# A hybrid diffusion trunk step on one core: output projections tile by tile, each tile's norm, turn and router scores beside the next tile

## The chip, the cores and the metric

The kernel runs on one core of a Trainium2 chip. The metric is the device time of one execution in microseconds. Everything is computed in float32.

## The reference, cut to what matters

There are 384 tokens of width 1024: 128 context tokens (tile 0) and 256 latent tokens (tiles 1 and 2), each tile being 128 tokens. Two layers share one form; only the mixer differs.

```python
# for each layer l (0: GLA + RWKV-7 heads; 1: latent attention + differential attention)
shift, scale, gate, shift2, scale2, gate2 = silu(cond) @ w_mod[l] + b_mod[l]
h = rms_norm(x, g0) * (1 + scale) + shift
x = x + gate * (mixer(h @ w_in) @ w_out)          # output projection, 1024 -> 1024
h = rms_norm(x, g1) * (1 + scale2) + shift2
x = x + gate2 * moe(h)                            # router scores, top 2 of 16 experts
```

The conditioning differs between context (tile 0) and latent tokens (tiles 1 and 2). In `moe`, the scores are `sigmoid(h @ w_router)`, two experts of one group are chosen for each token, and the two results are added with normalised weights.

## The kernel before

The program is written by hand for each engine. Every engine has its own block of code and waits on counters: `tick(engine, name)` counts an instruction and records its name, and `when(name)` is the value of the counter that another engine waits for. So the order on each engine is the order of the text, and there is no scheduler. Waits between stages are `end(engine, stage)` and `meet(...)`: the one records an engine's count at the end of a stage, the other waits for it.

**Memory.** `x` holds the three token tiles, `hT` the turned (transposed) activations as eight blocks of 128 features by 384 tokens, `ring` three slots of 2 MB for weights, and `arena` everything else, laid out anew for each stage. `PB` is PSUM with eight banks of 512 columns. `tok` is two work buffers in the arena; `tokm` is the first, and `xn`, the scaled rows of the norm, is two tiles laid over it. `gatev` holds the gates as full rows, so that they can be multiplied into a projection. They come from a column form: VectorE writes four diagonal matrices (`diagonals`, L1711), TensorE multiplies them by a matrix of ones (`spread_gates`, L647) into banks 4 and 5, and VectorE copies the result (`gate_rows`, L1720).

**Output projection.** TensorE waits until all three tiles' turned mixer results (`mT`) are copied, then runs `project` (L665): for each half of 512 output columns, for each of the three tiles, eight matmuls (one for each 128 features) into banks 0 to 3 in turn. After each half it spreads four gates, so `spread_gates(l, 0)` stands between the halves and `spread_gates(l, 1)` behind both. VectorE's `residual` (L1933) writes the diagonals, copies the gate rows, and for each block multiplies the bank by the gate and adds it to `x`; in the middle it writes the second diagonals over the first, and at its end it copies the second gate rows. Then come the ends of the stage `mixer{l}` on the three engines.

**Norm, router.** After that the norm starts for all tiles together. ScalarE squares each tile with a sum (`squares`, L1347), VectorE makes the variance, ScalarE one root for three tiles, VectorE the reciprocal and the scaled rows (`scaled`). TensorE turns a tile by eight transposes into banks 6 and 7 (`norm`, L654), and `modulated` applies scale and shift on the way to `hT`: VectorE (L1743) takes bank 6, ScalarE (L1353) bank 7. Then `router` (L978) on TensorE computes the scores of all three tiles, 128x16 for each, into one bank, turns the modulated tokens back into rows (`htok`, 24 transposes, which ScalarE copies), and computes the places of the tokens in the experts' lists. ScalarE's sigmoid and VectorE's `route` (L1951) make from it the rows for the dispatch.

**Experts.** SP loads the three weight matrices of each expert. Expert 0 goes to the ring as soon as the output projection has read its last weights, expert 1 to the arena once the stage `mixer{l}` has ended on all engines, and the others after the routing. POOL loads the routing constants (`cmoe`) after the same stage, scatters the token rows to DRAM (`dispatched`), and reads them back for each expert. After the last expert POOL gathers two result rows for each token into `yg`, a semaphore for each tile (`combined{t}`). The end of `experts(l)` on ScalarE multiplies each tile's first result by its weight (`chosen0`), and the end of `experts(l)` on VectorE (L2070) adds the second, multiplies by the gate and adds to `x` (`x_moe`). This is the combination.

**Layer 1** starts with the same norm (`norm(1, 0)`) for all tiles, then `project` for the input projection, four chunks of up to 512 columns by three tiles, whose results both ScalarE and VectorE copy (`copies`). SP asks for the first three chunks when the last gather has landed. POOL loads layer 1's small tables after the end of `moe0`.

## Time and profile before

| what | us |
|---|---|
| median of 3 runs | 1790.35 (1785.69 to 1791.0) |
| the profiled execution | 1788.06 |
| its span in the profile | 1786.40 |
| TensorE matmul busy | 1368.5 (77%) |
| TensorE weight load busy | 928.3 (52%) |
| VectorE busy | 548.5 (31%) |
| ScalarE busy | 319.3 (18%) |
| GpSimd busy | 167.0 (9%) |

The profile comes from one execution, and its own time lies 1.66 us above its span, for what comes before the first and after the last instruction. Busy time says how long an engine had something running, not that it was needed. A float32 matmul stands as two rows, so a product of 24 matmuls is listed as x48. The granted clock (PEclk) is given as a share of TensorE's full 2.4 GHz; 0.50 means 1.2 GHz. In a timeline, the bracket at the end of a row is the idle time ahead of it on its engine and what ended that. Helper functions issue nearly all instructions, so line numbers are those of helpers (L619 every matmul, L622 every transpose, L1323 every ScalarE function, L1679 to L1698 VectorE's), and a stage is found by its tiles and its time.

### The profile page before, as it was taken

What the parts mean: (1) busy time and instruction counts of PE and PEld (TensorE: products, weight loads), DVE (VectorE), ACT (ScalarE), POOL (GpSimd) and SP (SyncE); (2) the same over time, 40 slices, a digit from 0 to 9 for tenths busy, and PEclk for the clock granted to TensorE, in tenths of its full rate; (3) what the DMA queues carried; (4) which work ended last, traced back from release to release, by engine and by line L of the source; (5) the groups of instructions that cost most, each with busy time, mean ns of one, the idle gap of its engine ahead of it and who ended that gap; (6) DMA issues with size and microseconds to landing.
All of it is one profiled execution on the core that took longest, in us unless ns stands there. A gap on an engine that the chain in (4) does not pass through costs nothing.

```text
span 1786.4 us, 38606 instructions
## 1 busy us (share of the span) xinstructions
PE 1368.5 (77%) x16696; PEld 928.3 (52%) x16696; DVE 548.5 (31%) x1209; ACT 319.3 (18%) x661; POOL 167.0 (9%) x242
## 2 busy tenths in 40 slices
PE   4977869989896697399877739766788857997783
PEld 1447734467785244399544414333465346984441
DVE  1234323134453433311110140265565450110112
ACT  2132211142222002100000030222353020000001
POOL 1012300023331000100000030010000001000001
PEclk8999879999998686699998959877688957999997
DMA  9565153310002706289999772224100255999995
GB/s 385 227 210 154 31 214 142 141 49 3 3 3 79 297 22 290 97 303 404 389 395 399 287 265 94 94 108 159 77 1 1 99 215 186 369 395 401 385 419 200
DMA packets 42712, 356.99 MB, mean 200 GB/s; under 512 B 5755, under 2 KB 10699, under 8 KB 24272
## 3 DMA queue, kind: packets, MB, share of 16 engines
q1 hardware_dynamic: 21456, 302.11, 42.8%
q0 software_dynamic: 9312, 30.85, 5.2%
q10 hardware_dynamic: 11808, 22.03, 3.9%
q8 instruction: 108, 1.77, 0.4%
q14 instruction: 28, 0.23, 0.0%
HBM read 323.95 MB, written 31.01 MB: 199 GB/s over the span
## 4 chain that ended last, share of the span: by engine, by line
PE 61%; DMA 19%; DVE 11%; issue 4%; ACT 4%; POOL 1%; SPq 1%; ACTq 0%; DVEq 0%; POOLq 0%
PE PB L619 55%; DMA arena<-in_w_moe 13%; DVE arena L1679 6%; PE PB L622 5%; DMA ring<-in_w_mod 3%; ACT arena L1323 2%; DVE small L1692 1%; DVE arena L1686 1%; DVE hT L1682 1%; DMA arena<-expert_out,rows_i 1%; POOL dispatched L562 1%; DMA arena<-in_rw_g 0%; DMA dispatched<-arena,rows_i 0%; ACT L1323 0%; DVE arena L1683 0%
## 5 line engine op out<-in xcount | busy, mean ns | idle before, releaser
L619 PE MATMUL PB<-arena 64*64 64x64 f32 (+6 forms) x9378 | 488.8, 300 | 88.5 <-DMA arena<-in_w_moe 38.5
L619 PEld LDWEIGHTS PB<-arena 64*64 64x64 f32 (+3 forms) x9378 | 379.9, 132 | 178.4 <-issue 72.7
L619 PE MATMUL PB<-ring,hT 128*128 128x512 f32 (+1 forms) x720 | 316.0, 600 | 7.2 <-DVE hT L1682 2.6
L622 PE MATMUL PB<-cst,arena 128*128 128x128 f32 (+2 forms) x790 | 136.5, 316 | 186.3 <-DVE arena L1683 63.2
L619 PE MATMUL PB<-ring,arena 128*32 128x256 f32 (+2 forms) x3648 | 218.7, 396 | 31.7 <-DMA ring<-in_w_moe 30.2
L619 PEld LDWEIGHTS PB<-ring,hT 128*128 128x128 f32 x720 | 140.4, 197 | 177.1 <-issue 171.4
L622 PEld LDWEIGHTS PB<-cst,arena 128*128 128x128 f32 (+2 forms) x790 | 101.6, 166 | 233.5 <-issue 110.6
L619 PEld LDWEIGHTS PB<-ring,arena 128*32 128x32 f32 x3648 | 159.0, 114 | 83.5 <-DMA ring<-in_w_moe 36.9
L1323 ACT ACTIVATE arena<-PB 128x256 f32<-128x256 f32 (+4 forms) x207 | 95.5, 461 | 494.8 <-PE PB L619 453.8
L2057 DVE TENSOR_TENSOR arena<-arena,PB 128x256 f32<-128x256 f32 (+1 forms) x32 | 15.1, 471 | 363.8 <-ACT arena L1501 363.8
L1689 DVE COPY arena<-PB 128x512 f32<-128x512 f32 (+6 forms) x81 | 45.4, 560 | 180.8 <-PE PB L619 169.5
L619 PE MATMUL PB<-ring,scT 128*32 128x512 f32 x384 | 62.5, 788 | 42.9 <-DMA ring<-in_w_mod 42.9
L1679 DVE TENSOR_TENSOR arena<-arena,PB 128x256 f32<-128x256 f32 (+1 forms) x117 | 51.7, 442 | 123.7 <-PE PB L619 119.8
L472 POOL TENSOR_TENSOR arena<-arena,cst 128x256 f32<-128x256 f32 x72 | 48.5, 695 | 348.9 <-DVE arena L1679 308.4
L1501 ACT ACTIVATE arena<-PB 128x256 f32<-128x256 f32 (+1 forms) x32 | 13.6, 424 | 364.4 <-PE PB L619 364.4
L1679 DVE TENSOR_TENSOR arena<-arena 128x512 f32<-128x512 f32 (+7 forms) x124 | 70.4, 568 | 19.9 <-DMA arena<-in_rw_g 9.2
L619 PEld LDWEIGHTS PB<-cst,gate 128*128 128x128 f32 x192 | 34.2, 267 | 40.8 <-issue 36.0
L2068 DVE COPY arena<-PB 128x256 f32<-128x256 f32 (+1 forms) x32 | 15.2, 475 | 117.6 <-PE PB L619 117.6
L619 PEld LDWEIGHTS PB<-ring,scT 128*32 128x32 f32 x384 | 12.3, 132 | 73.9 <-issue 36.8
L619 PE MATMUL PB<-cst,gate 128*128 128x2 f32 x192 | 34.2, 303 | 19.5 <-DVE modT L1679 17.9
L1323 ACT ACT_TABLE_LOAD x29 | 37.2, 1283 | 40.7 <-PE PB L619 23.0
L619 PE MATMUL PB<-arena,cst 128*128 128x512 f32 x80 | 40.9, 622 | 4.3 <-ACT arena L1323 2.7
(139 smaller groups left out, 906.0 us busy)
## 6 DMA issues: line engine op xcount, KB each, us to landing
ring<-in_w_moe SPq DMA_DIRECT2D x48, 2048.0 KB, 15.4
arena<-in_w_moe SPq DMA_DIRECT2D x48, 2048.0 KB, 18.3
ring<-in_w_mod SPq DMA_DIRECT2D x24, 2048.0 KB, 8.0
ring<-in_w_mix SPq DMA_DIRECT2D x22, 2048.0 KB, 8.0
dispatched<-gate ACTq DMA_DIRECT2D x1, 8320.0 KB, 39.3
arena<-dispatched POOLq DMA_DIRECT2D x20, 256.0 KB, 9.3
arena<-dispatched POOLq DMA_DIRECT2D x12, 384.0 KB, 4.1
expert_out<-gate ACTq DMA_DIRECT2D x1, 3456.0 KB, 15.6
```

Source lines behind the costliest of these rows:

```text
L472: nc.gpsimd.tensor_tensor(out, a, b, ALU.mult).then_inc(*tick("pool", *name))
L562: pool.indirect_dma_start(Xd, bass.IndirectOffsetOnAxis(ap=rows_i[:, 3 * ch + t:3 * ch + t + 1], axis=0), htok[:, t, :], None).then_inc(se ...
L619: return nc.tensor.matmul(out, lhsT, rhs, start=start, stop=stop, **k)
L622: return nc.tensor.transpose(out, in_, ident[0:n, 0:n])
L1323: step(nc.scalar.activation(out, in_, f, **k), *name)
L1679: step(V.tensor_tensor(out, a, b, op), *name)
L1682: step(V.tensor_scalar(out, a, s1, s2, op0, op1) if op1 is not None else V.tensor_scalar(out, a, s1, None, op0), *name)
L1686: step(V.scalar_tensor_tensor(out=out, in0=a, scalar=s, in1=b, op0=op0, op1=op1), *name)
L1689: step(V.tensor_copy(out, a), *name)
L1692: step(V.tensor_reduce(out, a, AX.X, op), *name)
L2057: V.tensor_tensor(hid[:, b, 0:n], sil[:, b, 0:n], PB[:, 4 + b, 0:n], ALU.mult).then_inc(L["S"]["hid"], 1)
L2068: V.tensor_copy(yb[:, b, n:2 * n], PB[:, 7, 0:n]).then_inc(L["S"]["y_v"], 1)
```

## The change

The output projection goes tile by tile: for each tile both halves, a block (`block_of`) at a time. Between blocks TensorE turns the tile before (`norm` for one tile) and computes its scores (`scores`), and the first gates are spread after the very first block. It waits for the turned result of one tile at a time. VectorE's `residual` follows the same order, and after each tile makes its variance, its reciprocal and its scaled rows (`norm_rows`); ScalarE squares and takes the root tile by tile (`square`) with its squares in a buffer of their own (`sqb`). The copies of the gate rows are now ScalarE's. The second diagonals have their own buffer (`diag[1]`) and are written after the first tile; the second gates are spread at the start of `router`, ahead of the turn of the tokens, into banks 6 and 7. The router's scores go to bank 5 instead of bank 0. On VectorE the stage `mixer{l}` ends after the last addition, on ScalarE after the first gate rows, on TensorE after the scores of the tile before the last.

In the combination of layer 0, tile 0 is squared, scaled and turned as soon as it is combined, and the modulation of a tile stands in VectorE's queue behind the combination of the next. `in_projection` starts with tile 0 of the first chunk and turns the next tile after five of the block's eight matmuls. All work of the reference is kept.

```diff
+        diag = [t.rearrange("p a n -> p (a n)").rearrange("p (a n) -> p a n", n=512) for t in tok]
+        sqb = arena[:, 22352:22352 + D]
+        order = [(0, 1, 2), (0, 1, 2)]
...
             def spread_gates(l, s):
                 for n in range(4):
+                    bank = 4 + 2 * s + n % 2
                     pe.wait_ge(*when("diag", l, s, n))
-                    claim(4 + n % 2, "gate", l, s, n)
-                    mm(PB[:, 4 + n % 2, :], C("ones"), tokm[:, n, :]).then_inc(*tick("pe", "spread", l, s, n))
+                    claim(bank, "gate", l, s, n)
+                    mm(PB[:, bank, :], C("ones"), diag[s][:, n, :]).then_inc(*tick("pe", "spread", l, s, n))
+
+            def block_of(name, n, t, w, ncol, bank, middle=None):
+                claim(bank, *name, "evac", n, t)
+                for k in range(KD):
+                    ins = mm(PB[:, bank, 0:ncol], hTv[:, k, t * P:(t + 1) * P], w[:, k, 0:ncol], k == 0, k == KD - 1)
+                    if k == KD // 2 and middle:
+                        middle()
+                ins.then_inc(*tick("pe", *name, "p", n, t))
+
+            def in_projection():
+                norm(1, 0, (0,))
+                for n in range(4):
+                    w = chunk_landed("oin", n)
+                    for t in range(TILES):
+                        if n == 0:
+                            for b in range(2):
+                                pe.wait_ge(*when("hT", 1, 0, t, b))
+                        block_of(("oin",), n, t, w, min(512, ODD - 512 * n), (TILES * n + t) % 4,
+                                 (lambda: norm(1, 0, (t + 1,))) if n == 0 and t + 1 < TILES else None)
+                    seen[("oin", n)] = ("pe", count["pe"])
+
+            def out_projection(l):
+                pe.wait_ge(sem("ld_router"), 32)
+                w = [chunk_landed("outp", l, n) for n in range(2)]
+                for j, t in enumerate(order[l]):
+                    for b in range(2):
+                        pe.wait_ge(*when("mT", l, t, b))
+                    for n in range(2):
+                        block_of(("outp", l), n, t, w[n], 512, (2 * j + n) % 4)
+                        seen[("outp", l, n)] = ("pe", count["pe"])
+                        if j == 0 and n == 0:
+                            spread_gates(l, 0)
+                        if j and n == 0:
+                            norm(l, 1, (order[l][j - 1],))
+                        if j and n == 1:
+                            scores(l, order[l][j - 1])
...
             def router(l):
-                pe.wait_ge(sem("ld_router"), 32)
-                for t in range(TILES):
-                    for b in range(2):
-                        pe.wait_ge(*when("hT", l, 1, t, b))
-                claim(0, "scores", l)
...
+                spread_gates(l, 1)
...
-                project(("outp", l), (0, 1, 2), 2, D, lambda n: spread_gates(l, n))
+                out_projection(l)
                 end("pe", f"mixer{l}")
-                norm(l, 1)
+                norm(l, 1, order[l][2:])
+                scores(l, order[l][2])
                 router(l)
...
+            def square(l, s, t, *ready):
+                act.wait_ge(*when(*ready))
+                fn(sqb, xv[:, t, :], ACT.Square, "sq", l, s, t, accum_out=small[:, t:t + 1])
+                act.wait_ge(*when("var", "norm", l, s, t))
+                fn(small[:, t:t + 1], small[:, t:t + 1], ACT.Sqrt, "root", "norm", l, s, t)
...
+                gate_rows(l, 0)
                 end("act", f"mixer{l}")
-                norm(l, 1)
+                for t in order[l]:
+                    square(l, 1, t, "x_mid", l, t)
+                    modulated(l, 1, (t,))
...
+                gate_rows(l, 1)
...
+                chosen(l, 0)
+                chosen(l, 1)
+                if l == 0:
+                    square(1, 0, 0, "x_moe", 0, 0)
+                chosen(l, 2)
                 end("act", f"moe{l}")
+                if l == 0:
+                    modulated(1, 0, (0,))
+                    for t in (1, 2):
+                        square(1, 0, t, "x_moe", 0, t)
+                        modulated(1, 0, (t,))
...
+            def norm_rows(l, s, t, j):
+                v = small[:, t:t + 1]
+                dve.wait_ge(*when("sq", l, s, t))
+                ts(v, v, 1.0 / D, EPS, ALU.mult, ALU.add, "var", "norm", l, s, t)
+                dve.wait_ge(*when("root", "norm", l, s, t))
+                step(V.reciprocal(v, v))
+                if s:
+                    dve.wait_ge(*when("spread", l, 0, 3))
+                if j == 2:
+                    dve.wait_ge(*when("xnT", l, s, order[l][0] if s else 0, 1))
+                ts(xn[:, j % 2, :], xv[:, t, :], v, None, ALU.mult, None, "xn", l, s, t)
...
             def residual(l):
                 diagonals(l, 0)
-                gate_rows(l, 0)
-                for n in range(2):
-                    for t in range(TILES):
+                for j, t in enumerate(order[l]):
+                    cond = 0 if t == 0 else 1
+                    for n in range(2):
                         dve.wait_ge(*when("outp", l, "p", n, t))
...
+                        tt(xs, xs, gated, ALU.add, *(("x_mid", l, t) if n else ()))
+                        if j and n == 0:
+                            modulated(l, 1, (order[l][j - 1],))
+                    if j == 2:
+                        end("dve", f"mixer{l}")
+                    norm_rows(l, 1, t, j)
+                    if j == 0:
                         diagonals(l, 1)
-                gate_rows(l, 1)
+                modulated(l, 1, order[l][2:])
...
                 experts(l)
-                end("dve", f"moe{l}")
+                for t in range(TILES):
+                    combine(l, t)
+                    if t == 2:
+                        end("dve", f"moe{l}")
+                    if l == 0:
+                        if t:
+                            modulated(1, 0, (t - 1,))
+                        norm_rows(1, 0, t, t)
+                if l == 0:
+                    modulated(1, 0, (2,))
```

## Rows read from the trace of the kernel before

**Rows 1.** Page of the profile, the chain that ended last, by engine
```profile
PE 61%; DMA 19%; DVE 11%; issue 4%; ACT 4%; POOL 1%; SPq 1%; ACTq 0%; DVEq 0%; POOLq 0%
```

**Rows 2.** Chain in order of time, layer 1: start us, length us, engine, tile
```profile
1369.91 24.46 PE PB L619 x52
...
1440.10 10.41 PE PB L619 x48
```

**Rows 3.** Timeline, layer 0, output projection: start us, length us, engine, operation
```profile
628.56 1.95 PE L622 MATMUL PB<-cst,arena 128*128 128x128 f32 x8
...
631.66 23.22 PE L619 MATMUL PB<-ring,hT 128*128 128x512 f32 x48 [1.16 <-DVE hT L1689]
...
658.50 20.76 PE L619 MATMUL PB<-ring,hT 128*128 128x512 f32 x48
...
679.30 1.28 SPq L395 DMA_DIRECT2D ring<-in_w_moe  x3
...
679.37 0.69 DVE L1679 TENSOR_TENSOR arena<-PB,gate 128x512 f32<-128x512 f32 x1 [5.45 <-PE PB L619]
...
684.55 1.30 SPq L395 DMA_DIRECT2D arena<-in_w_moe  x3
```

**Rows 4.** Timeline, layer 0, norm and router scores
```profile
684.70 1.06 ACT L1323 ACTIVATE arena<-x 128x1024 f32<-128x1024 f32 x1 [64.55 <-DVE small L1689]
...
688.57 0.20 ACT L1323 ACTIVATE small<-small 128x3 f32<-128x3 f32 x1 [0.37 <-DVE small L1682]
...
689.09 1.54 DVE L1683 TENSOR_SCALAR arena<-x,small 128x1024 f32<-128x1024 f32 x2
...
689.90 1.97 PE L622 MATMUL PB<-cst,arena 128*128 128x128 f32 x8 [6.28 <-DVE arena L1683]
...
699.90 1.93 ACT L1323 ACTIVATE hT<-PB,modT,mulA 128x128 f32<-128x128 f32 x4 [1.27 <-PE PB L622]
...
702.08 10.39 PE L619 MATMUL PB<-wrout,hT 128*128 128x16 f32 x48 [2.28 <-ACT hT L1323]
```

**Rows 5.** Timeline, layer 0, turn of the tokens, places, dispatch, first experts
```profile
712.32 4.11 PE L622 MATMUL PB<-cst,hT 128*128 128x128 f32 x24
...
718.77 2.18 PE L619 MATMUL PB<-small,arena 128*128 128x16 f32 x18 [2.35 <-DVE small L1679]
...
722.38 0.17 DVE L1689 COPY arena<-PB 128x16 f32<-128x16 f32 x1
...
731.26 1.04 POOL L562 DMA_INDIRECT dispatched<-arena,rows_i  x1 [45.72 <-DVE arena L1692]
...
761.59 0.88 PE L622 MATMUL PB<-cst,arena 96*128 96x96 f32 x8
```

**Rows 6.** Timeline, combination of layer 0 and input projection of layer 1
```profile
1032.61 1.28 DVE L1686 SCALAR_TENSOR_TENSOR arena<-arena,gatek 128x1024 f32<-128x1024 f32 x1 [11.77 <-ACT arena L1323]
...
1037.80 48.30 SPq L388 DMA_DIRECT2D ring<-in_w_mix  x4
...
1042.92 1.23 DVE L1679 TENSOR_TENSOR x<-x,arena 128x1024 f32<-128x1024 f32 x1
...
1048.36 1.28 ACT L1323 ACT_TABLE_LOAD   x1 [0.43 <-DVE small L1682]
...
1063.30 80.41 PE L619 MATMUL PB<-ring,hT 128*128 128x512 f32 x192 [2.28 <-ACT hT L1323]
```

**Rows 7.** Busy time by stretch: PE, PEld, DVE, ACT, POOL, PEclk, DMA share, GB/s
```profile
687.00:688.00 1.00, 0.00 (x0) 0.00 (x0) 0.00 (x0) 0.97 (x2) 0.00 (x0) 0.83 1.07 459
...
702.00:712.50 10.50, 10.42 (x49) 10.45 (x50) 0.00 (x0) 0.00 (x0) 0.00 (x0) 0.50 0.88 373
...
712.00:714.00 2.00, 2.00 (x11) 2.00 (x11) 0.00 (x0) 1.43 (x2) 0.00 (x0) 0.50 0.02 8
...
714.00:716.00 2.00, 2.00 (x16) 2.00 (x15) 1.64 (x5) 1.87 (x5) 0.00 (x0) 0.76 0.00 0
```

**Rows 8.** Tile ring, 1030 to 1120 us: issue to landing of its five loads
```profile
DMA to landing us min/median/max: 7.7/7.9/19.4
```

More of the change, by code:

```diff
@@ L1341, in copies, with gate_rows @@
                         after(n)
-            def norm(l, s):
-                squares(l, s)
-                modulated(l, s)
+            def square(l, s, t, *ready):
[3 more added lines that the diff above has]
+                fn(small[:, t:t + 1], small[:, t:t + 1], ACT.Sqrt, "root", "norm", l, s, t)
+            def gate_rows(l, s):
+                if l == 0 and s == 0:
+                    act.wait_ge(sem("xd_zero"), 32)
+                for n in range(4):
+                    act.wait_ge(*when("spread", l, s, n))
+                    fn(gatev[:, n // 2, s, 512 * (n % 2):512 * (n % 2) + 512], PB[:, 4 + 2 * s + n % 2, :], ACT.Copy, "gate", l, s, n)
             def squares(l, s):
@@ L1610, in _ @@
                 if l == 1:
-                    norm(1, 0)
                     copies(("oin",), (0, 1, 2), 4, ODD, O)
@@ L2351, in _ @@
                 residual(l)
-                end("dve", f"mixer{l}")
-                norm(l, 1)
                 if l == 1:
```

72 lines of the change are left out of this document (27 added, 45 removed).

## The prediction

> **What bounds the kernel now.** I read the chain that ended last first, then the timeline around the three places the diff touches, then the busy time by stretch. By engine the chain is TensorE 61%, DMA 19% and VectorE 11% [rows 1]: TensorE is the bound where it is fed, and the rest is stretches where one engine waits for another. The changed places are all on this chain, so time removed there is removed from the end.
>
> In layer 0 the output projection runs as two groups of 48 rows. Each is one 512-column half for three tiles; a matmul stands as two rows, so one tile and half, a block, is 16 rows. The second group takes 20.76 us, 0.433 us a row, so 6.92 us a block. The first takes 23.22 us, so starting cold costs 2.5 us. Between the groups lie the four gate matmuls: 658.50 − 654.88 = 3.6 us [rows 3]. All tiles end together at about 679.3. Then nothing but the serial norm follows: gate rows until 684.5, three squares from 684.70, root, scaling, three turns, scores from 702.08 to 712.47 [rows 3, 4]. From 679.3 to 712.5 TensorE runs nothing wide except four gate matmuls. Its granted clock falls to one half (1.2 GHz) at about 687.7 (0.83 over the stretch 687 to 688) and is 0.50 in all of the scores [rows 7]. The combination repeats this: VectorE combines three tiles one after the other, 1032.61 to 1044.15, and the input projection starts only at 1063.30 [rows 6].
>
> **Output projection and scores.** (a) Start. TensorE waited for the copies of the last turned tile. Now it asks for tile 0 only, done long ago, and starts when its turns end, at 628.56 + 1.95 = 630.5 instead of 631.66 [rows 3]: 1.1 us gained.
>
> (b) TensorE up to the end of the last block: six blocks 41.5, cold start 2.5, four gate matmuls 3.6 (their copies are now ScalarE's, which is idle there), two turns of eight transposes, one set of scores. Warm transposes: eight of 96 columns took 0.88 [rows 5]; with 128 I take 1.1, with 1.97 as the upper end [rows 4], together 2.2. Scores of one tile are 16 rows; 18 rows of that shape at the full clock took 2.18 [rows 5], so 1.9. Sum 51.7: the last block ends at 682.2, some 3 us later than now.
>
> The norm of tiles 0 and 1 costs nothing because it is hidden: after a tile's second half there is a whole block of 6.92 us before TensorE asks for its scaled rows, and the chain of (c) to that point is 4.4. Without this cover each would cost that 4.4. VectorE's queue at this place also holds the second diagonals, behind the scaling of tile 0, so they delay only an eviction that has a free bank in front of it.
>
> (c) The last tile, now alone. Eviction and addition 0.1 + 0.69 + 0.7 = 1.5 [rows 3]. One square instead of three: from the first square to the root took 3.87 for three, at 1.06 each; a third is 1.3, less two squares leaves 1.75, and I take 1.5. Root and reciprocal 0.5, scaling 0.8 [rows 4]. With hand-offs 4.4, so turns at 686.7. Then 1.97 for turns and 0.1, 1.93 for ScalarE's half, 0.25 hand-off, scores 10.39/3 = 3.5 at the half clock [rows 4]: 694.4 against 712.47. Saved 18.1.
>
> Here the Trainium skill gives another result ("TensorE: Matmul & The Clock Gate", "Why this matters for your kernels"): keep TensorE continuously busy and without long gaps, and it keeps its higher clock. The trace disagrees in part: 10.4 us of back-to-back scores stayed at 0.50 [rows 7]. By the page the tail would be warm; that is a rival below.
>
> (d) The routing tail. The second gate matmuls, before in front of the norm, now stand between scores and the turn of the tokens, ahead of the places. VectorE asks for the places at 722.38, 9.9 us after the scores [rows 5]. TensorE now needs for four gate matmuls 3.6 warm [rows 3] to 6.9 (twice 0.433 for 8 rows), 24 transposes 3.3 to 5.9 (eight of them 1.1 to 1.97), places 2.2. Low end 9.1: nothing lost. High end 15.0: 5.1 lost. A cold start on wide work cost 2.5 in all [rows 3], so I take 3.6 + 2.7 for the gates, 3.6 for the transposes and 2.2, 12.1: 2.2 lost. ScalarE's four gate copies and six token copies are hidden behind VectorE's routing.
>
> Net 15.9 in layer 0. In layer 1 start to scores is 1440.10 + 10.41 − 1369.91 = 80.6 [rows 2] against 80.8: same parts, 15.7.
>
> (e) Queues. SP loads the first two experts when the projection's weights are read and the mixer has ended: before 679.30 and 684.55 [rows 3], now 682.4 and 683.8. They stopped at about 712 [rows 7], so now at about 715. The first scatter goes from 731.26 to 715.4 [rows 5]: they just miss each other. POOL's load of routing constants goes with the second and is not wanted for 15 us.
>
> **Combination.** Tile 0 is combined at 1032.61 + 3.85 = 1036.5 [rows 6]. Its square and the variance take 1.5, the Sqrt table load 1.28 [rows 6], root and reciprocal 0.5, scaling 0.8 [rows 4]: 1040.6. Turns until 1042.6. VectorE meanwhile combines tile 1 until 1044.5 and only then scales and shifts the turned tile 0, at most 1.93: start at 1046.4 + 0.1 instead of 1063.30, 16.8 saved. Tiles 1 and 2 are turned inside blocks, 2 × 1.1 = 2.2 spent; their norms end 3 to 5 us before they are wanted. The ring loads are issued at 1037.80; the quickest took 7.7 [rows 6, 8], 1045.5: just in time. POOL's loads for layer 1 go 7 us later, with the whole input projection, 80 us, in hand [rows 6]. Net 14.6.
>
> "ScalarE: Activation LUTs" of the Trainium skill, "What ACT_TABLE_LOAD costs", adds a drain to the load, about 2.66 us for a switch. The trace's load took 1.28 [rows 6], the price used above, and ends there with no drain shown; by the page the whole sum would be 1.4 us less.
>
> **Sum.** 15.9 + 15.7 + 14.6 = 46.2. The profiled execution took 1788.06 (span 1786.40), so 1741.9; it lay 2.3 under the median of the runs, 1790.35, so I say 1744. The bounds of (d), −2.2 to +2.9 in each layer, and the spread of the runs give this case its own range, 1738 to 1752.
>
> **Rivals.** *Warm tail* (0.12): the clock stays at 2.4 GHz through the last tile. Turns −0.9, scores −1.6, the 2.2 of (d) gone: 4.7 a layer, 1744 − 9.4 = 1734.6. Against it: now, too, the clock fell in the squares that follow the last wide matmul, with turns still ahead [rows 4, 7].
>
> *Late weights* (0.10): the ring's first chunk lands later than 7.7 after issue, at worst 19.4 [rows 8]: start at 1057.2, 10.8 lost, 1755. For it: no margin; against: the first of a queue should be its quickest.
>
> *Clock re-entry* (0.08): each narrow piece between blocks lets the clock fall, and the next block starts cold, 2.5 us. Three places in each output projection and two in the input projection: 8 × 2.5 = 20, 1764. Against it: a piece is 1 to 2 us long; the 3.6 us of gate work, wide itself, shows nothing.
>
> *Scatter in the load's way* (0.06): weights end after the dispatch begins. A transfer in a full queue landed up to 11.7 later than the quickest [rows 8]: up to 23 for two layers, 1767.
>
> *Slower* (0.03): the clock is not only dropped but stays at 1.2 GHz through the interleaved projections, since narrow work never raised it in the scores [rows 7]. Two output projections 2 × (41.5 − 2.5) and the input projection about 76 [rows 6] more: 154 lost against 46 gained, 1898. It decides once TensorE is at the lower level for over 46/154 = 30% of these stages' warm time.
>
> **How the numbers follow.** The forecast has 0.61. 1733 to 1764 leaves out the 0.03, most of the 0.06, and the outer parts of the rest. All cases but the slow one are faster by over 0.3% (5.4 us), which is about what a measurement of this kernel can tell from no change. I leave 0.01 for within it, as mixtures: 0.96, 0.01, 0.03.
>
> **What would show it.** In the timeline: scores of tiles 0 and 1 between 48-row groups now broken into 16s; scores of the last tile 63 to 65 us after the projection's start instead of 81; the places ending 1 to 5 us after VectorE is ready; start of the input projection 14 us after the first combination operation instead of 31; a full granted clock after the first block of each projection. Wrong if a wait for weights stands before the input projection, if the blocks' rows are longer than 0.433, or if the stretch from dispatch to the combination is not as long as before.

## The result and the profile after

The changed kernel takes 1728.9 us (median of 8 runs, 1722.92 to 1732.4) where the kernel before takes 1789.57 (8 runs, 1785.69 to 1794.08): a ratio of 0.9659, interval 0.9638 to 0.9679. That is faster, as forecast, but by 60.7 us and not by 46; 1728.9 lies below the low end of the range, 1733. The profiled execution took 1733.15 (span 1731.4), 54.9 less than that of before, so part of the miss is in the stages and part in how a profiled execution stands to its median. Both are taken apart below.

TensorE is busy 1356.5 us (78%), VectorE 538.7, ScalarE 330.1, GpSimd 166.7. The chain that ended last is of the same kind, with two points more on TensorE; it answers to [rows 1]:

```profile
PE 63%; DMA 18%; DVE 10%; issue 4%; ACT 3%; SPq 1%; POOL 1%; ACTq 0%; DVEq 0%; POOLq 0%
```

The output projection of layer 0, timeline of after; the rows answer to [rows 3]:

```profile
628.50 8.19 PE L622 MATMUL PB<-ring,hT 128*128 128x512 f32 x16
...
636.52 3.84 PE L622 MATMUL PB<-arena,cst 128*128 128x512 f32 x8
...
640.20 13.90 PE L622 MATMUL PB<-ring,hT 128*128 128x512 f32 x32
...
653.93 1.04 PE L625 MATMUL PB<-cst,arena 128*128 128x128 f32 x8
...
654.80 7.03 PE L622 MATMUL PB<-ring,hT 128*128 128x512 f32 x16
...
661.67 1.85 PE L622 MATMUL PB<-wrout,hT 128*128 128x16 f32 x16
```

The two groups of 48 are now blocks with a set of turns (L625, x8) or scores (x16 into 16 columns) between them, and no bracket ahead of any: nobody waits in here. Only starts are used for sums, since a row's end overlaps the next start. First block 636.52 − 628.50 = 8.02; gates 3.68; two blocks 13.73, which is 0.429 a row; turns 0.87; block 6.87; scores 1.71.

Then the tail and the routing, timeline of the same stretch; the rows answer to [rows 4] and [rows 5]:

```profile
679.84 1.06 ACT L1361 ACTIVATE arena<-x 128x1024 f32<-128x1024 f32 x1 [6.45 <-DVE x L1741]
...
682.65 1.97 PE L625 MATMUL PB<-cst,arena 128*128 128x128 f32 x8 [2.72 <-DVE arena L1745]
...
684.71 1.93 ACT L1361 ACTIVATE hT<-PB,modT,mulA 128x128 f32<-128x128 f32 x4 [3.17 <-PE PB L625]
...
686.79 3.57 PE L622 MATMUL PB<-wrout,hT 128*128 128x16 f32 x16 [2.17 <-ACT hT L1361]
...
690.19 6.39 PE L622 MATMUL PB<-arena,cst 128*128 128x512 f32 x8
...
696.42 2.83 PE L625 MATMUL PB<-cst,hT 128*128 128x128 f32 x24
...
699.09 2.08 PE L622 MATMUL PB<-small,arena 128*128 128x16 f32 x18
...
701.28 0.17 DVE L1751 COPY arena<-PB 128x16 f32<-128x16 f32 x1 [1.05 <-PE PB L622]
...
710.16 1.04 POOL L565 DMA_INDIRECT dispatched<-arena,rows_i  x1 [29.29 <-DVE arena L1754]
```

Two brackets matter. TensorE waits 2.72 us for the scaled rows of the last tile and 2.17 for its modulated halves; this is what is left of a norm that filled 679.3 to 702.08 before. And VectorE now waits 1.05 for the places, where before it had no wait [rows 5].

Busy time by stretch, same columns as [rows 7]:

```profile
628.50:630.50 2.00, 2.00 (x4) 0.97 (x4) 1.77 (x4) 0.00 (x0) 0.00 (x0) 0.50 0.00 0
...
630.50:632.50 2.00, 2.00 (x5) 0.81 (x5) 1.84 (x3) 0.00 (x0) 0.00 (x0) 0.92 0.00 0
...
680.00:682.00 2.00, 0.00 (x0) 0.00 (x0) 0.48 (x3) 1.19 (x3) 0.54 (x1) 1.00 0.76 303
...
682.00:684.00 2.00, 1.35 (x7) 1.36 (x8) 0.72 (x2) 0.00 (x0) 0.00 (x0) 0.50 1.04 442
...
708.00:710.00 2.00, 0.00 (x0) 0.00 (x0) 1.73 (x8) 0.00 (x0) 0.00 (x0) 0.50 0.94 401
...
710.00:712.00 2.00, 0.00 (x0) 0.00 (x0) 1.79 (x7) 0.00 (x0) 1.53 (x2) 0.50 0.34 131
```

The granted clock is back at full after some 2 us of the first block, and stands at 0.50 from 682 on, just before the last turns begin. The last two lines show the weights' load ending where the first scatter (710.16) starts; by the trace its last part landed 2.1 us after that.

The combination, timeline, answering to [rows 6]:

```profile
1011.89 1.28 DVE L1748 SCALAR_TENSOR_TENSOR arena<-arena,gatek 128x1024 f32<-128x1024 f32 x1 [12.15 <-ACT arena L1361]
...
1016.79 34.01 SPq L391 DMA_DIRECT2D ring<-in_w_mix  x4
...
1017.28 1.28 ACT L1361 ACT_TABLE_LOAD   x1 [0.35 <-DVE small L1744]
...
1025.56 6.82 PE L622 MATMUL PB<-ring,hT 128*128 128x512 f32 x10 [3.64 <-DVE hT L1744]
...
1032.21 1.04 PE L625 MATMUL PB<-cst,arena 128*128 128x128 f32 x8
```

From the first combination operation to the input projection: 13.7 us, where it was 30.7.

**Where the time came from.** Marks of the same events in both traces cut them into stages. Us of each stage before and after:

| stage | before | after | saved | forecast |
|---|---|---|---|---|
| up to the last turns of the mixer, layer 0 | 630.51 | 628.71 | 1.8 | 0 |
| from there to the first scatter, layer 0 | 100.75 | 81.45 | 19.3 | 15.9 |
| to the first gather (experts) | 293.55 | 293.82 | −0.3 | 0 |
| to the end of the input projection | 118.90 | 104.42 | 14.5 | 14.6 |
| to the last turns of layer 1's mixer | 225.05 | 223.99 | 1.1 | 0 |
| from there to the first scatter, layer 1 | 100.47 | 80.98 | 19.5 | 15.7 |
| the rest | 317.17 | 318.03 | −0.9 | 0 |

Sum 55.0 against 46.2. The two output projections hold 7.2 of the 8.8 between them. The 1.8 of the first row is not the change's: in the thirteen traces with the new output projection, that projection starts anywhere from 626.0 to 634.1.

### The profile page after: what moved, and what is told of

It is laid out like the page before. It is cut to its first block, busy times and chain, and to the rows that moved or that the text cites. A ratio compares the mean times of both kernels' runs of the same rounds, so it can differ in the third digit from the quotient of the medians.

```text
span 1731.4 us, 38643 instructions
## 1 busy us (share of the span) xinstructions
PE 1356.5 (78%) x16696; PEld 917.5 (53%) x16696; DVE 538.7 (31%) x1202; ACT 330.1 (19%) x683; POOL 166.7 (10%) x242
## 4 chain that ended last, share of the span: by engine, by line
PE 63%; DMA 18%; DVE 10%; issue 4%; ACT 3%; SPq 1%; POOL 1%; ACTq 0%; DVEq 0%; POOLq 0%
PE PB L622 57%; DMA arena<-in_w_moe 13%; DVE arena L1741 6%; PE PB L625 5%; DMA ring<-in_w_mod 3%; ACT arena L1361 2%; DVE small L1754 1%; DVE arena L1748 1%; DMA arena<-expert_out,rows_i 1%; POOL dispatched L565 1%; DMA arena<-in_rw_g 1%; DMA dispatched<-arena,rows_i 1%; DVE x L1741 0%; DMA arena<-dispatched 0%; DVE arena L1751 0%
## 5 line engine op out<-in xcount | busy, mean ns | idle before, releaser
L625 PE MATMUL PB<-cst,arena 128*128 128x128 f32 (+2 forms) x790 | 131.3, 308 | 154.0 <-DMA arena<-dispatched 49.7
L625 PEld LDWEIGHTS PB<-cst,arena 128*128 128x128 f32 (+2 forms) x790 | 98.8, 162 | 199.9 <-issue 79.9
L1741 DVE TENSOR_TENSOR arena<-arena,PB 128x256 f32<-128x256 f32 (+1 forms) x117 | 51.7, 442 | 124.5 <-PE PB L622 120.7
L1361 ACT ACTIVATE gate<-PB 128x512 f32<-128x512 f32 x40 | 23.9, 597 | 174.1 <-PE PB L622 173.9
L622 PE MATMUL PB<-cst,gate 128*128 128x2 f32 x192 | 33.0, 297 | 19.5 <-DVE modT L1741 17.9
L622 PE MATMUL PB<-arena,cst 128*128 128x512 f32 x80 | 45.9, 695 | 2.8 <-ACT arena L1361 2.7
## 6 DMA issues: line engine op xcount, KB each, us to landing
ring<-in_w_moe SPq DMA_DIRECT2D x48, 2048.0 KB, 15.3
```

Of the source, the lines that this page charges most:

```text
L622: return nc.tensor.matmul(out, lhsT, rhs, start=start, stop=stop, **k)
L625: return nc.tensor.transpose(out, in_, ident[0:n, 0:n])
L1361: step(nc.scalar.activation(out, in_, f, **k), *name)
L1741: step(V.tensor_tensor(out, a, b, op), *name)
```

## The experiments

In each the kernel before ran on the same chip; each result gives the median, the range where it matters, and the ratio. "The stage" is the time from the start of the output projection to the first scatter, layer 0 and layer 1: 99.6 and 99.3 us before, 81.7 and 81.2 after. The diffs are against the changed kernel unless said. Some kernels add matmuls whose result is not used; it is said where.

### The whole again, and its two halves

The changed kernel, unchanged, with two kernels that each hold half of the change, on one chip.

> The changed kernel once more, beside the others on the same chip. Two traces gave 55.0 us between the spans (1786.4 and 1731.4), the medians 60.7 (1789.57 and 1728.9). If the 5.7 between them is the spread of executions (the runs of after lie from 1722.9 to 1732.4), this gives a gain of 55 to 62 us, and its trace has the same stages: 61 to 62 us from the projection's start to the last scores, 13 to 14 from tile 0 combined to the input projection. The rival, that part of the gain lies ahead of the changed places (layer 0's projection starts 1.8 us earlier in the trace of after), expects the same 1.8 to 2 us again.

1733.24 (1724.93 to 1735.54), ratio 0.9701 [0.9673, 0.9729], 52.9 less, just under the 55 to 62 expected; stage 82.1 and 81.1. The projection of layer 0 starts at 632.11 here, so the earlier start of the first trace did not come again.

The second is the kernel before with the combination's half alone, `combine`, `chosen`, `square`, `norm_rows` and this:

```diff
-                    norm(1, 0)
-                    for t in range(TILES):
-                        for b in range(2):
-                            pe.wait_ge(*when("hT", 1, 0, t, b))
-                    project(("oin",), (0, 1, 2), 4, ODD)
+                    in_projection()
```

> Only the combination of layer 0 and the input projection are changed, the output projections are those of before. By stages the combination is worth 14.6 in the traces (20.7 ahead at its start, 35.3 at the end of the input projection), so about 1775 us, 14 to 16 faster than before. If the parts are not independent, because an earlier end of the projections had brought something here, it is off by over 3 us.

1770.34, ratio 0.9904 [0.9874, 0.9935], 15.8 less. First gather to the end of the input projection took 104.6, as after; the stage stayed at 100.4 and 99.0.

The third is the changed kernel with the old combination put back (TensorE's part of the edit; ScalarE's and VectorE's norm go back with it):

```diff
-                    in_projection()
+                    norm(1, 0)
+                    for t in range(TILES):
+                        for b in range(2):
+                            pe.wait_ge(*when("hT", 1, 0, t, b))
+                    project(("oin",), (0, 1, 2), 4, ODD)
```

> Only the two output projections with their norm, turns and scores are changed, the combination and the norm of layer 1 are those of before. The traces give 19.3 and 19.6 us for the two layers, so 39 us faster than before, about 1750. My prediction's own terms would make it 31.6. With the combination alone it should add up to the whole; a sum over 3 us short or long says that the parts act on each other.

1752.08, ratio 0.9824 [0.9783, 0.9865], 34.1 less where 39 was expected; stage 82.4 and 81.0, as in the whole, and first gather to the end of the input projection 119.1, as before. By medians the halves give 15.8 + 34.1 = 49.9 beside 52.9 for the whole, 3.0 short, which is the limit that the expectation had set and about what medians move. By stages each half keeps its own value without the other (104.6 in the one, 82.4 and 81.0 in the other). So no action of one on the other is seen, and what the forecast missed in the stages is in the projections' half.

### What the first block costs

The forecast took 2.5 us for a cold start and the trace shows 1.1. Theory: TensorE now goes from the turns straight into the projection, and the idle time ahead of it was what made the start longer. The edit puts the old wait for all tiles' turned results back, and nothing else:

```diff
-                for j, t in enumerate(order[l]):
+                for t in order[l]:
                     for b in range(2):
                         pe.wait_ge(*when("mT", l, t, b))
+                for j, t in enumerate(order[l]):
```

> The changed kernel with the old wait: the projection starts only when all three turned tiles are copied. My term (a) priced this at 1.1 us a layer, the start alone. Theory, the 1.16 us of idle ahead of the start also lengthens the cold start: the first block of 16 rows took 8.2 to 8.7 in layer 0 and 7.9 in layer 1 in six traces without the idle, against cold costs of 2.5 and 2.0 with it, so the first block takes 8.9 to 9.4 here and the stage is 2 us longer a layer. Rival, the length of the cold start is chance: the first block keeps its 7.9 to 8.7 and 1.1 us a layer is all.

1736.19 (1726.99 to 1738.62), ratio 0.9709 [0.9685, 0.9733]. Timeline of this kernel, the first block in layer 0 and in layer 1:

```profile
631.79 9.43 PE L622 MATMUL PB<-ring,hT 128*128 128x512 f32 x16 [1.05 <-DVE hT L1752]
...
1339.07 9.06 PE L622 MATMUL PB<-ring,hT 128*128 128x512 f32 x16 [1.05 <-DVE hT L1752]
```

The first block takes 9.43 and 9.06, where the changed kernel has 8.19 and 7.92 (twelve traces with the direct start: 8.2 to 8.7, and 7.8 to 7.9). An idle 1.05 us ahead costs itself and another 1.0 or so of cold start. Busy time by stretch of this kernel shows the clock at 0.50 until 635.00, and the mean of 0.63 after that puts its rise at some 636.5, 4.7 us after the block's start; in the changed kernel the mean of 0.92 over 630.5 to 632.5 puts the rise at 630.8, 2.3 us after the start:

```profile
631.00:633.00 2.00, 1.21 (x2) 0.73 (x3) 1.92 (x3) 0.00 (x0) 0.00 (x0) 0.50 0.00 0
633.00:635.00 2.00, 2.00 (x3) 0.78 (x3) 1.39 (x2) 0.00 (x0) 0.00 (x0) 0.50 0.00 0
635.00:637.00 2.00, 2.00 (x4) 0.85 (x3) 0.00 (x0) 0.00 (x0) 0.00 (x0) 0.63 0.00 0
```

From the mixer's last turns to the end of the last block it loses 2.5 and 2.4 us; to the first scatter only 1.4 (82.8 and 82.4 instead of 81.5 and 81.0). The difference is made up behind the last block: the last tile's turns are 0.4 and 0.1 shorter, and the wait for the places fell from 1.05 and 0.92 to 0.34 and nothing. The first block is as the theory said, outside all twelve others; the stage lost 1.4 and not 2.

### Where the scores stand

The first tries the other order: the scores of all tiles behind the last norm.

```diff
-                        if j and n == 1:
-                            scores(l, order[l][j - 1])
...
-                scores(l, order[l][2])
+                for t in order[l]:
+                    scores(l, t)
```

> The turns stay between the blocks, but the scores of tiles 0 and 1 go back behind the last tile's norm, all three in one stretch. Theory, scores ran at the lower clock in the kernel before and run at the full one between blocks: the projection ends 3.4 us earlier (two sets of 1.7), the end needs two more sets at 3.57 each, so 3.7 us later at the sigmoid, in each layer, 7 to 8 slower than the changed kernel. Rival, the saving of the change is the norm's alone and scores cost the same wherever they stand: no difference, 0 plus or minus 1.

1734.89, ratio 0.9713 [0.9686, 0.974]; stage 83.9 and 82.2, so 2.2 and 1.1 more, 3.3 in all where I had worked out 7 to 8. Timeline of this kernel:

```profile
678.86 1.97 PE L625 MATMUL PB<-cst,arena 128*128 128x128 f32 x8 [4.41 <-DVE arena L1744]
...
680.62 10.26 PE L622 MATMUL PB<-wrout,hT 128*128 128x16 f32 x48
```

The 48 rows start right behind the turns, in the 2.17 us in which the changed kernel waits for the last tile's halves. Scores ahead of the last block are paid in full; scores in the gap are partly free. I had left that cover out, and also that VectorE's wait for the places would shrink (1.05 and 0.92 to 0.26 each). It suggests the next one: keep the order, but move only tile 0's scores from between the blocks to the gap behind tile 1's.

```diff
-                        if j and n == 1:
-                            scores(l, order[l][j - 1])
+                        if j == 2 and n == 1:
+                            scores(l, order[l][1])
...
                 end("pe", f"mixer{l}")
+                scores(l, order[l][0])
                 norm(l, 1, order[l][2:])
```

> The changed kernel with one edit: tile 0's scores behind those of tile 1, after the last block, where TensorE waits 2.7 us. Theory, work of TensorE ahead of the last block is on the path and the same work behind it is hidden: start to first scatter 1.7 us shorter a layer, 79.5 to 80.4, 3.4 in all. Rival, what the scores of two tiles in a row let fall in the clock costs it again (turns and last scores at 1.97 and 3.57 are that already, so at most 0).

1725.14 (1715.47 to 1732.16), ratio 0.9652 [0.9626, 0.9677]; stage 79.6 and 78.2. Timeline:

```profile
682.24 4.42 PE L622 MATMUL PB<-wrout,hT 128*128 128x16 f32 x32
...
686.82 1.97 PE L625 MATMUL PB<-cst,arena 128*128 128x128 f32 x8 [0.16 <-DVE arena L1746]
...
690.96 3.57 PE L622 MATMUL PB<-wrout,hT 128*128 128x16 f32 x16 [2.17 <-ACT hT L1362]
```

In layer 0 the wait of 2.72 ahead of the turns is down to 0.16, filled with work that stood on the path. The stage is 2.1 us shorter there, where 1.7 was worked out, and 3.0 in layer 1, where the turns also ran warm, in 1.15.

### Is the tail cold because TensorE is idle ahead of it?

The *warm tail* of the forecast, tried: three unused matmuls of 512 columns in the wait for the last tile's scaled rows.

```diff
                 end("pe", f"mixer{l}")
+                pe.wait_ge(*when("gate", l, 0, 2))
+                for n in range(3):
+                    mm(PB[:, 4, :], C("ones"), cst[:, 0:512])
                 norm(l, 1, order[l][2:])
```

> The changed kernel with three matmuls of 512 columns more (ones by constants, result not used) on TensorE in each layer, in the 2.7 us in which it waits for the last tile's scaled rows. Theory, the last tile's tail and the gate matmuls behind it pay for the clock at 1.2 GHz: the clock stays full, turns go from 1.97 to 1.04, the last scores from 3.57 to 1.85, the second gate matmuls from 6.2 to 3.6 and VectorE's wait of 1.05 for the places goes: 3.5 to 4 us less a layer, 7 to 8 in all. Rival, the fall of the clock comes in the short narrow work that follows anyway: nothing gained, or at most the 0.9 of the turns, and up to 0.5 a layer lost where the added work runs past the scaled rows.

1730.48, ratio 0.9691 [0.9666, 0.9717]; stage 80.1 and 77.8, that is 1.6 and 3.4 less, 5.0 in all where 7 to 8 was expected (and 3.0 of that is lost again behind the scatter of layer 1, see the packed tail below). Timeline of this kernel: turns and scores in layer 0, then the scores in layer 1, and busy time by stretch over both places:

```profile
680.57 1.09 PE L625 MATMUL PB<-cst,arena 128*128 128x128 f32 x8
...
683.84 3.57 PE L622 MATMUL PB<-wrout,hT 128*128 128x16 f32 x16 [2.17 <-ACT hT L1364]
...
1387.45 1.93 PE L622 MATMUL PB<-wrout,hT 128*128 128x16 f32 x16 [2.17 <-ACT hT L1364]
```

```profile
682.00:684.00 2.00, 0.16 (x1) 0.19 (x2) 1.01 (x3) 1.60 (x4) 0.00 (x0) 0.89 0.98 416
...
684.00:686.00 2.00, 2.00 (x11) 2.00 (x11) 0.00 (x0) 0.00 (x0) 0.00 (x0) 0.50 1.07 456
...
1388.00:1390.00 2.00, 2.00 (x15) 1.70 (x15) 0.00 (x0) 0.54 (x1) 0.00 (x0) 1.00 1.01 429
```

With work ahead, the turns run warm in both layers, 1.09 us instead of 1.97. The second gap, 2.17 us, decides the scores: in layer 0 the clock was gone before them (3.57), in layer 1 not (1.93), with the same code and the same gap. Half right: what TensorE does in the gap ahead sets the clock, but a gap of this length goes either way. The Trainium skill ("TensorE: Matmul & The Clock Gate", "Why this matters for your kernels") asks for work without long gaps. For the first gap the runs agree: 1.97 became 1.09 when it was filled. For the second they bear it out in layer 0 only.

The next fills the first gap with work that is needed, the four second gate matmuls, whose copies ScalarE then makes around the last square:

```diff
             def router(l):
-                spread_gates(l, 1)
...
+                spread_gates(l, 1)
                 norm(l, 1, order[l][2:])
...
                 for t in order[l]:
+                    if t == order[l][2]:
+                        gate_rows(l, 1, (0,))
                     square(l, 1, t, "x_mid", l, t)
                     modulated(l, 1, (t,))
+                gate_rows(l, 1, (1, 2, 3))
...
-                gate_rows(l, 1)
```

> The second gate matmuls move from behind the last scores into TensorE's wait for the last tile's scaled rows (banks 2, 3, 4 and 2 again), one gate copy ahead of the last square, three ahead of the sigmoid. Theory: four wide matmuls take 3.5 us at the full clock where 2.7 is free, so 0.8 later at the turns; turns 0.9 shorter at the full clock; scores 1.7 shorter where the clock holds (it did in layer 1 of the run with the filled gap, not in layer 0); the places' wait of 1.0 gone: 1 to 3 us less a layer, 2 to 6 in all against the changed kernel. Rival, the clock falls in the narrow tail anyway, and the late turns cost the 0.8: nothing to 1 us gained a layer.

1730.24, ratio 0.9689 [0.9661, 0.9717]; stage 81.0 and 80.4, 0.7 and 0.8 less than the changed kernel, as the rival of the expectation had it. Timeline of this kernel:

```profile
681.27 0.60 ACT L1361 ACTIVATE gate<-PB 128x512 f32<-128x512 f32 x1 [7.59 <-PE PB L622]
...
681.90 1.06 ACT L1361 ACTIVATE arena<-x 128x1024 f32<-128x1024 f32 x1
...
684.71 1.09 PE L625 MATMUL PB<-cst,arena 128*128 128x128 f32 x8 [0.96 <-DVE arena L1748]
```

The last block ends at 678.53. The square starts at 681.90, 3.4 us later; in the changed kernel 1.6 us later (678.23 to 679.84). It stands in ScalarE's queue behind the gate copy, which waits for its matmul until 681.27. The matmul itself starts only at 680.07, behind the 1.7 us of tile 1's scores. The turns are warm, but start 6.2 us after the last block instead of 4.4: 1.8 us of what was taken off the routing are given back here, on the engine that had been called idle.

I then filled the second gap too, with two unused matmuls, and put the modulation of the combination's tile 0 ahead of tile 1's combination, the order of the test at the end of this part.

> The gates in the gap, VectorE's new order in the combination, and two wide matmuls whose result is not used between the last turns and the last scores (1.7 us in a wait of 2.2). Theory, the clock is what the tail pays: the last scores take 1.9 us in both layers, and against the changed kernel 3 to 4 us a layer plus 0.9 go, 7 to 9 in all, near 1721 in the units of the first runs. Rival, the filling delays more than the clock gives: at most the 2 to 6 us of the gates alone.

1732.98, ratio 0.9718 [0.9678, 0.9759]; stage 80.7 and 80.0. With both gaps filled, turns and scores ran warm in both layers (1.10 and 1.09, 1.93 and 1.93). That filling is enough here; that it is always needed is not shown, since one layer of two kept the clock with the second gap open. But the held square was still there (6.2 again), and of the 7 to 9 us that were expected in all only about 1 a layer came. The held square, 1.8 us a layer, is one reason; the rest was not taken apart.

The last version places every piece by what these runs showed: tile 0's scores and one unused matmul in the first gap, two gate matmuls in the second, one behind the scores, one behind the places, and no gate copy ahead of the square. TensorE's part of the edit:

```diff
-                        if j and n == 1:
-                            scores(l, order[l][j - 1])
+                        if j == 2 and n == 1:
+                            scores(l, order[l][1])
...
                 end("pe", f"mixer{l}")
+                scores(l, order[l][0])
+                pe.wait_ge(*when("gate", l, 0, 2))
+                mm(PB[:, 4, :], C("ones"), cst[:, 0:512])
                 norm(l, 1, order[l][2:])
+                spread_gates(l, 1, (0, 1))
                 scores(l, order[l][2])
...
-                spread_gates(l, 1)
+                spread_gates(l, 1, (2,))
...
                 ins.then_inc(*tick("pe", "places", l))
+                spread_gates(l, 1, (3,))
```

> A version of its own: tile 0's scores move behind the last block into TensorE's wait for the last scaled rows, with one wide matmul whose result is not used behind them; two of the second gate matmuls stand between the last turns and the last scores, one behind these, one behind the places. Theory (the last block's end sets the tail, everything that fits the waits behind it is free, and the clock holds): projection 1.7 us shorter, last scores 1.7 shorter, turns 0.9 shorter, the wait for the places gone (1.0): from the projection's start to the first scatter 76.5 us in each layer where the changed kernel has 81.2 to 82.1, and 9 to 10.5 us less in all. Rival, the clock falls during 3.4 us of scores in a row: the turns and last scores stay at their long times, 79 to 80 a layer, 4 to 5 in all.

1724.82 (1718.55 to 1730.81), ratio 0.9659 [0.9635, 0.9684]; stage 79.0 and 76.0. Layer 1 is as the theory had it (76.5), layer 0 as its rival (79 to 80). Timeline of layer 1:

```profile
1378.36 3.64 PE L622 MATMUL PB<-wrout,hT 128*128 128x16 f32 x32
...
1382.94 1.09 PE L625 MATMUL PB<-cst,arena 128*128 128x128 f32 x8
1383.87 1.88 PE L622 MATMUL PB<-arena,cst 128*128 128x512 f32 x4
1386.21 1.93 PE L622 MATMUL PB<-wrout,hT 128*128 128x16 f32 x16 [0.45 <-ACT hT L1366]
```

Here turns and scores are warm and the gap ahead of the last scores is 0.45. In layer 0 the clock fell inside the 32 rows of scores, although TensorE never stopped; busy time by stretch of the same kernel, both layers:

```profile
680.00:682.00 2.00, 2.00 (x14) 2.00 (x14) 0.43 (x3) 1.24 (x3) 0.54 (x1) 0.67 0.82 336
...
682.00:684.00 2.00, 2.00 (x5) 1.18 (x6) 0.64 (x1) 0.00 (x0) 0.00 (x0) 0.50 1.02 434
...
1380.00:1382.00 2.00, 2.00 (x19) 2.00 (x20) 0.26 (x3) 1.35 (x3) 0.54 (x1) 1.00 0.72 270
```

PE is busy 2.00 of 2.00 in both layers, but in one the clock falls to half within the stretch (mean 0.67), and in the other it stays at 1.00. To be sure of a difference this small, the changed kernel and this version ran once more, side by side.

> The changed kernel a third time. If the difference between the first two timings (60.7 and 52.9 us) is the spread of executions, this lies between 52 and 61 and the mean of the three near the 55 of the stages. If it is again near 60, the stages of the two first traces miss 5 us somewhere. Its trace has 81 to 82.2 us from the projection's start to the first scatter in both layers.

1727.1 (1721.61 to 1732.96), ratio 0.9655 [0.9619, 0.9691]; stage 81.8 and 81.2.

> The packed tail beside the changed kernel on one chip. Theory by stages: 79.0 and 76.0 from start to first scatter in its first trace against 81.7 and 81.2, so 8 us less than e12. Rival, the 3 us of layer 0 and 5 of layer 1 hang on when the clock falls and are less in most executions: 3 to 6 us less.

1722.64 (1717.58 to 1729.9), ratio 0.9623 [0.9591, 0.9655]; stage 79.3 and 75.9. The medians differ by 4.5 us and the ratios' intervals overlap; the stages differ by 2.5 + 5.3 = 7.8. The traces show where 3.2 of the difference goes: behind the first scatter of layer 1. Timeline of GpSimd and busy time by stretch of the packed tail, then GpSimd in the changed kernel:

```profile
1408.18 1.02 POOL L565 DMA_INDIRECT dispatched<-arena,rows_i  x1 [25.66 <-DVE arena L1762]
...
1423.09 1.24 POOL L573 DMA_DIRECT2D arena<-dispatched  x2 [7.53 <-DMA dispatched<-arena,rows_i]
```

```profile
1414.00:1416.00 2.00, 0.00 (x0) 0.00 (x0) 0.00 (x0) 0.00 (x0) 1.26 (x2) 0.50 1.01 412
```

```profile
1425.10 1.24 POOL L573 DMA_DIRECT2D arena<-dispatched  x2 [4.34 <-DMA dispatched<-arena,rows_i]
```

GpSimd reads the scattered rows back 14.9 us after the first scatter instead of 11.7 (1425.10 − 1413.37), because it waits 7.53 us for the last scatter's landing instead of 4.34. The scatter now starts so early that the experts' weights are still coming in: their last part landed 6.9 us after it, against 2.2 in layer 1 of the changed kernel. The first timing of the packed tail and the kernel with three unused matmuls show the same in layer 1 (weights 6.9 and 6.7 us behind the first scatter, waits of 7.54 and 7.32). In every other case the weights landed at most 3.4 us behind it and the wait was 4.2 to 4.4. This is the *scatter* rival of the forecast, which the changed kernel only came near to. That the weights in the queue cause the later landing is inferred from these cases; no run moved the weights alone.

So the packed tail gains 7.8 us in the two stages and gives 3.2 back, which leaves 4.6 beside the 4.5 of the medians, closer than medians of six executions can be trusted to. It is then worth no more than the single move of tile 0's scores: that one took 1725.14 on the same chip on which the packed tail took 1724.82.

### What comes next in the combination

VectorE modulates the turned tile 0 before it combines tile 1, which the changed kernel does after.

```diff
                     if l == 0:
-                        if t:
+                        if t == 2:
                             modulated(1, 0, (t - 1,))
                         norm_rows(1, 0, t, t)
+                        if t == 0:
+                            modulated(1, 0, (0,))
```

> In the combination VectorE scales and shifts the turned tile 0 ahead of combining tile 1. VectorE's order holds the input projection now (3.64 us wait, ended by VectorE): without it ScalarE's half is done 1.6 us earlier. Theory with the weights' landing as a bound (issued 1016.79, 7.8 us to landing, so 1024.6 against a start at 1025.56): 0.9 us gained, and the wait before the input projection then ends on the ring's load. Rival, tiles 1 and 2 come later by what tile 0 gained and TensorE waits for their turns: nothing gained, up to 1 us lost.

1736.05, ratio 0.9708 [0.9681, 0.9734]. First gather to the start of the projection 20.6 instead of 21.6 (21.8 in the repeat); to its end 104.3 instead of 104.4 (104.0): nothing is left, as the rival of the expectation had it. Timeline of this kernel:

```profile
1029.65 7.16 PE L622 MATMUL PB<-ring,hT 128*128 128x512 f32 x10 [2.48 <-DMA ring<-in_w_mix]
```

The bracket names the load of the weights. It was issued at 1021.70 and landed 7.9 later; in the changed kernel it was issued at 1016.79 and landed at 1024.7, 0.8 before the projection starts. The load is the next bound, 1 us behind the modulation, and the last microsecond went to later waits within the projection (0.29 us for tile 1 in this trace).

## Why the prediction was wrong on the range and right on the mechanism

Point by point, by its own terms. In layer 0 they missed by 0.25 in (a), 2.0 in (b), 0.1 in (c) and 1.15 in (d), which is the 3.4 that the table shows.

**(a) Start.** 1.4 saved against 1.1. The projection starts at 628.50, 0.2 before the last turns count as ended.

**(b) TensorE up to the last block: the step that failed.** Forecast 51.7, measured 678.23 − 628.50 = 49.7, and 49.5 in layer 1. The cold start was priced at 2.5, the value with a wait ahead of it, though (a) had just removed that wait; it is 8.02 − 6.92 = 1.1. Putting the wait back brings it back (9.43 against 8.19). Turns cost 0.87 each and not 1.1, scores 1.71 and not 1.9, because rows overlap at their ends and only starts add up. Together 1.4 + 0.5 + 0.2 = 2.1, in each layer.

**(c) The last tile.** Right: 690.36 − 678.23 = 12.1 against 12.2, with its parts as worked out, 4.4 to the turns, 1.97, 3.57. The clock was at 0.50, as the forecast had said against the *warm tail*. That rival does not come by itself; it came only when the gaps were filled, in both layers in one kernel and in layer 1 in the packed tail. 1728.9 lies nearer to its 1734.6 than to 1744, but that is chance: its mechanism is absent from this trace.

**(d) The routing: one term too large.** The gate matmuls took 6.2, as priced (6.3), and warmed the clock for what follows: the 24 transposes took 2.7 and not 3.6. Wait for the places 1.05 and 0.92, forecast 2.2. That gives 1.2 a layer. The term that was mis-sized is mainly the transposes, priced between cold and warm.

**(e) Queues.** Right in its effect, but the two do not just miss each other. The weights were issued at 678.26 and their last part landed at 712.3; the first scatter is at 710.16, not at 715.4, so they overlap by 2.1 us. That cost nothing: scatter to first gather 293.8 against 293.6. The *scatter* rival lies just beyond: with an overlap of 6.7 to 6.9 us, in layer 1 of three traces, the dispatched rows came 3.0 to 3.2 us later.

**Combination.** 14.5 against 14.6, with the steps where they were put: start 13.7 us after the first combination operation, forecast 14; table load 1.28. The Sqrt behind the load starts 0.02 after its end, so the trace shows no drain of the kind that "ScalarE: Activation LUTs" of the Trainium skill adds ("What ACT_TABLE_LOAD costs"), and the sum without it holds. *Late weights* did not happen, by 0.8 us, and is what the next improvement meets.

**Clock re-entry, Slower.** No: every later block still takes 6.9 us, behind turns, scores and gates alike.

**From 1744 to 1728.9.** Of 15.3 us (the sum was 1744.2 before rounding), 7.2 are the two output projections, 1.6 the other stages, which nobody changed. The other 6.5 are in how a profiled execution stands to its median: before it lay 2.3 under, so the forecast went up by 2.3; after it lies 4.2 over. The 20 executions of the changed kernel in three timings lie from 1721.6 to 1735.5, median 1730.5; the three differences of medians are 60.7, 52.9 and 59.8, mean 57.8, beside the 55.0 of the stages. With the second of them, 52.9, the result would have been inside the range, so how far outside it fell is in part chance; the 7.2 in the stages are not. The range 1738 to 1752 was built from (d)'s bounds and some 2 us of spread. The bounds of (b), with a warm or short cold start at the low end (2.5 us a layer), were left out, and an execution's spread of ±6 us counted for too little. With both in, 1738 − 2 × 2.5 − 6, this case's range would have begun at 1727; the ±6 is a spread seen only afterwards. One of the forecast's own signs missed in the same direction: the last scores end 61.9 us after the projection's start, and 63 to 65 were announced.

Open is why the mean difference of medians lies 3 us above that of the stages, and why the clock falls in layer 0 in places where it stays in layer 1, with the same code.

## What to carry to other kernels

Work that an interleaved stage issues ahead of its last wide block is paid in full; the same work behind it, in the wait for the last tile's norm, is free up to the length of the wait (tile 0's scores moved there: 2.1 and 3.0 us shorter stages). Price a cold start by what stands ahead of it in the new order, not by the old row: 1.05 us of idle time made it 1 us longer. And when a copy is moved to an engine that looks idle, ask what critical instruction stands behind it in that queue: one 0.60 us copy, waiting for its matmul, held the square by 1.8 us. Last, follow a saving past the end of its stage: the packed tail brought the scatter forward by 5.3 us in layer 1 and lost 3.2 of them behind the weights that were still landing.

## What the runs showed of the hardware

- The granted clock rose 2.3 us into layer 0's first block when TensorE came straight from turns (2.3 to 3.4 in twelve traces), and 4.7 us into it when it had been idle for 1.05 us (first blocks 8.2 and 9.4 us).
- Back-to-back narrow work neither held nor lost the clock for certain: during 32 rows of 16 columns, with TensorE busy throughout, it fell to 0.50 in layer 0 and stayed at 1.00 in layer 1, in the packed tail.
- A gap of 2.17 us after warm turns left the clock at 0.50 in layer 0 (scores 3.57) and at 1.00 in layer 1 (1.93), in one execution.
- With the experts' weights landing up to 3.4 us after the first scatter, the last scatter landed 10.7 to 10.9 us after the first was issued; with weights landing 6.7 to 6.9 us after it, 13.9 to 14.1 us.
- Executions of the changed kernel lie within 0.5% of their median (20 executions, 1721.6 to 1735.5, median 1730.5), so changes of a few microseconds are read from stages in the traces rather than from medians.
